# A first stage worked by pairs of row tiles instead of all eight at once

## The chip, the cores and the metric

The kernel runs on one core of a Trainium2 chip. The metric is the device time of one execution in microseconds (us); three executions of the kernel before are known, and one more was profiled.

## The reference, cut to what matters

Two transformer blocks follow one another. Only the head of the first matters here: the latent and the context tokens (256 each, 1024 wide) are normalised, scaled and shifted by a modulation that comes from two vectors through a big matrix, and projected.

```python
def _ada(x, g, shift, scale):
    return rmsnorm(x, g) * (1.0 + scale) + shift

m_l = (jax.nn.silu(c) @ mod_w + mod_b)[:, None, :]       # mod_w: 1024 x 6144
m_c = jax.nn.silu(c_ctx) @ mod_w + mod_b
sh1_l, sc1_l, g1_l, sh2_l, sc2_l, g2_l = jnp.split(m_l, 6, axis=-1)
p_lat = _ada(x, norm1, sh1_l, sc1_l) @ w_in               # w_in: 1024 x 3328
p_ctx = _ada(ctx, norm1, sh1_c, sc1_c) @ w_in
```

Columns 0 to 1023 of the modulation are the shift and 1024 to 2047 the scale of this norm.

## The kernel before, in words

Everything is held transposed: 8 row tiles of 128 features by 512 tokens (256 latent, 256 context). `first_stage` (from line 2128) goes from the inputs to the product with `l0_w_in`; the stage after it starts when all engines have left it. The weights come in slots of 256 columns (1024 KB). The modulation takes its first 8 slots (0 to 3 are the shift, 4 to 7 the scale of two row tiles each), `w_in` takes 13, q = 0 to 12, through a ring of four buffers.

Each slot of the modulation goes through three engines (class Modulation, lines 402 to 475): `add` on TensorE (line 443) multiplies the slot by the two silu vectors, `copy` on ScalarE (line 451) takes the sums out of the PSUM bank into one buffer, and `fold` on TensorE (line 456) turns them into columns. There is one bank and one buffer, so add, copy and fold of a slot come one after another. `bias` (line 466) and `gain` (line 473) on VectorE then make shift and scale of all 8 row tiles at once.

The order of the work is written out by hand, engine by engine, with semaphores:

- SyncE (SP, from 2157) fetches constants, x and ctx, then 8 modulation slots through the ring, each from the fifth on waiting for the add of the slot that held its buffer (2164), then the first four slots of `w_in`, each again behind an add (2167).
- GpSimd (POOL, from 2178) issues 24 small fetches at once (2191, 2197). ScalarE (ACT) issues 31 fetches of small parameter rows, 13 ahead of its first computation (2268) and 18 behind it (2274).
- TensorE (PE, from 2202) transposes the tokens when all of them are in, feature tile by feature tile (2219); then come adds, folds, and 8 matmuls against ones that sum the squares (2208); the parameter rows are transposed (2233); behind the last fold come the products: for q = 0 row tile by row tile (2239), then slot by slot. A product is three matmuls (549, 550, 551) of 512 columns, since each operand is split into a high and a low part; a slot has 2 halves (m) by 8 row tiles (kt) by 3, so 48 matmuls.
- ScalarE squares the row tiles (2277), takes the inverse root over all partitions (2284, 2285), shifts and scales the odd row tiles (2294), makes the high parts of all (2299) and of the weights (522), and later takes the results out of PSUM (2306).
- VectorE (DVE) copies the transposed tokens out of PSUM (2331), multiplies by the root (2335), copies the parameter columns (2339), shifts and scales the even tiles (2325), and makes the low parts of the tiles (2356) and of the weights (529).

Of the kernel before, what the change touches and what calls it, by code (L numbers as in the profile page):

```python
# [34 lines left out]
P = 128  # L35
# [2092 lines left out]
def first_stage(net, mod, w_in):  # L2128

    nc, ins, n_first = net.nc, net.ins, mod.FIRST
    rows = net.PT[:, 31, 0:3 * P].rearrange("p (g m) -> p g m", m=P)
    tokens = net.PT[:, 0:2 * NCH, :].rearrange("p t m -> p (t m)").rearrange("p (t d) -> p t d", d=D)
    square, rstd, total = net.PT[:, 8:16, :], net.PT[:, 30, :], net.ps[6][:, :]
    HT, HR, OR = net.HT[:, :, :], net.HR[:, :, :], net.OR[:, :, :]
    parts = ((0, 0), (1, LAT))
    by_act = (1, 3, 5, 7)
    everything = slice(0, TOK)
    mod.spent(0, n_first - 1)  # L2140
    with Stage(net, "first") as st:
        const_in, c_in, rows_in, x_in, late_in = (st.sem("const_in"), st.sem("c_in"), st.sem("rows_in"), st.sem("x_in"),
                                                  st.sem("late_in"))
# [3 lines left out]
        squared, summed, rstd_ready, normed, aff_ready = (st.sem("squared"), st.sem("summed"), st.sem("rstd_ready"),  # L2147
                                                          st.sem("normed"), st.sem("aff_ready"))
# [4 lines left out]
        n_rows = sum(len(t) for t in ROWS) - 2  # L2153
        part = Part(net, st, "in0", w_in, Operand(OR, HR), banks=6)

        @st.sync
        def _(sp):
            sp.dma_start(net.CONST[:, 0:C_OVER], ins["const_1"][:, 0:C_OVER]).then_inc(const_in, 16)
            for n, name in enumerate(("x", "ctx")):
                for t in range(2):  # L2160
                    sp.dma_start(tokens[:, 2 * n + t, :], ins[name][0, P * t:P * t + P, :]).then_inc(x_in, 16)
# [12 lines left out]
            part.fetch_all(sp, None)  # L2174
            sp.wait_ge(late_in, 48)

        @st.gpsimd
        def _(pool):
# [14 lines left out]
            pool.wait_ge(zeroed, 2)  # L2193
# [8 lines left out]
        def _(pe):  # L2202
            ident = net.const(C_IDENT)

            def squares(some):
                for t in some:
                    pe.wait_ge(squared, t + 1)
                    last = nc.tensor.matmul(total, net.const(C_ONES), square[:, t, :], start=(t == 0), stop=(t == KT - 1))
                return last
# [4 lines left out]
            pe.wait_ge(x_in, 64)  # L2214
            for f in range(KT):
                if f >= 6:
                    pe.wait_ge(copied, f - 5)
                for t in range(4):
                    last = nc.tensor.transpose(net.ps[f % 6][:, P * t:P * t + P],
                                               tokens[:, t, P * f:P * f + P], ident)  # L2220
                last.then_inc(turned, 1)
            pe.wait_ge(c_ready, 2)
            mod.add(pe, 0, 0)
            squares(range(4))
            mod.add(pe, 1, 0)
            squares(range(4, KT)).then_inc(summed, 1)
            mod.add(pe, 2, 0)
            mod.add(pe, 3, 0)
            pe.wait_ge(rows_in, 16 * n_rows)
            pe.wait_ge(copied, 6)  # L2230
            for g, tile in enumerate(ROWS):
                r = sum(count for _, count in tile)
                nc.tensor.transpose(net.ps[3 + g][:, 0:r], rows[0:r, g, :], ident[0:r, 0:r]).then_inc(rows_turned, 1)
            for n in range(4, n_first):
                mod.add(pe, n, 0)
            mod.fold(pe, n_first - 1, 0)
            for m in range(2):
                part.ready(pe, 0, m)
            for kt in range(KT):
                pe.wait_ge(split_ready, kt + 1)  # L2240
                for m in range(2):
                    step = part.passes(0, m, kt, everything)
                    if kt == KT - 1:
                        step.then_inc(part.used, 1)
            for q in range(1, part.total):
                for m in range(2):
                    part.half(pe, q, m, everything)

        @st.scalar
        def _(act):  # L2250
# [7 lines left out]
            def fetch_rows(some):  # L2258
                for g, r, name, count in some:
# [4 lines left out]
                    act.dma_start(into, a.rearrange("(t p) -> t p", p=P)).then_inc(c_in if g == 0 and r < 16 else rows_in, 16)  # L2264
# [3 lines left out]
            fetch_rows(places[:13])  # L2268
# [5 lines left out]
            fetch_rows(places[13:])  # L2274
            for t in range(KT):
                act.wait_ge(copied, t + 1)
                act.activation(square[:, t, :], net.XT[:, t, :], ACT.Square).then_inc(squared, 1)
                if t == 3:
                    mod.copy(act, 0)
            load_log_exp(net, act)  # L2280
            mod.copy(act, 1)
            mod.copy(act, 2)
            act.wait_ge(summed, 1)
            link(act.activation(rstd, total, ACT.Ln, scale=1.0 / D, bias=net.eps(EPS)))
            act.activation(rstd, rstd, ACT.Exp, scale=-0.5).then_inc(rstd_ready, 1)
            for n in range(3, n_first):
                mod.copy(act, n)
            act.wait_ge(aff_ready, 1)
            for t in range(KT):
                if t in by_act:  # L2290
                    act.wait_ge(normed, t + 1)
                    for j, at in parts:
                        h = HT[:, t, at:at + LAT]
                        act.activation(h, h, ACT.Identity, scale=net.AFF[:, 0, t, j:j + 1],
                                       bias=net.MOD[:, t, j:j + 1]).then_inc(shifted_by_act, 1)
                    act.wait_ge(shifted_by_act, 2 * (t // 2) + 2)
                else:
                    act.wait_ge(shifted_by_dve, t // 2 + 1)
                act.activation(OR[:, t, :], HT[:, t, :], ACT.Copy).then_inc(high_ready, 1)
                if t in (0, 5):  # L2300
                    highs(t // 5)
            for q in range(part.total):
                highs(q + 2)
# [3 lines left out]
                if q == 0:  # L2307
# [4 lines left out]
        def _(dve):  # L2312
# [7 lines left out]
            def shift(t):  # L2320
                if t in by_act or t >= KT:
                    return
                for j, at in parts:
                    h = HT[:, t, at:at + LAT]
                    step = nc.vector.tensor_scalar(h, h, net.AFF[:, 0, t, j:j + 1], net.MOD[:, t, j:j + 1],
                                                   ALU.mult, ALU.add)
                step.then_inc(shifted_by_dve, 1)

            for f in range(KT):
                dve.wait_ge(turned, f + 1)  # L2330
                nc.vector.tensor_copy(net.XT[:, f, :], net.ps[f % 6][:, :]).then_inc(copied, 1)
# [4 lines left out]
            for g, tile in enumerate(ROWS):  # L2336
                r = sum(count for _, count in tile)
                dve.wait_ge(rows_turned, g + 1)
                nc.vector.tensor_copy(net.PAR[:, P * g:P * g + r], net.ps[3 + g][:, 0:r]).then_inc(cols_ready, 1)
            dve.wait_ge(cols_ready, 3)  # L2340
# [6 lines left out]
            link(mod.bias(dve, (0, n_first - 1), 0, n_first - 1))  # L2347
            mod.gain(0, 0).then_inc(aff_ready, 1)
            dve.wait_ge(aff_ready, 1)
            dve.wait_ge(normed, KT)  # L2350
            shift(0)
            for t in range(KT):
                if t % 2 == 0:
                    shift(t + 2)
                dve.wait_ge(high_ready, t + 1)
                nc.vector.tensor_tensor(HR[:, t, :], HT[:, t, :], OR[:, t, :].bitcast(F32),
                                        ALU.subtract).then_inc(split_ready, 1)
                if t in (0, 5):
                    lows(t // 5)
            lows(2)  # L2360
            dve.wait_ge(smalls_in, 16 * (6 + 5 + 1 + 4 + 8))
            skip = net.HEADROW[:, 32:40].rearrange("p (t h) -> p t h", h=2)
            for h in range(2):
                nc.vector.tensor_copy(net.DSKIP[64 * h:64 * h + 64, :], skip[64 * h:64 * h + 64, :, h])
            lam = net.LAMROW[:, :, :].rearrange("p (a b) d -> p a b d", b=2)
            link(nc.vector.tensor_tensor(lam[:, :, 0, :], lam[:, :, 0, :], lam[:, :, 1, :], ALU.mult))
# [1632 lines left out]
```

## Time and profile before

| what | us |
|---|---|
| three executions | 2080.92, 2082.36, 2089.46 |
| their median | 2082.36 |
| the profiled execution | 2075.71 |
| its span, first to last instruction | 2073.8 |
| mean granted TensorE clock, share of full | 0.965 |
| TensorE matmul busy in the span | 1892.9 (91%) |
| VectorE busy | 1189.5 (57%) |
| ScalarE busy | 835.3 (40%) |

The first stage is the first tenth of the span. In the profile, times are counted from the start of the span; an idle time in square brackets is that of the engine just before the instruction, with what ended it. The clock column is the share of full speed that TensorE was granted: 1.00 is 2.4 GHz and 0.50 is 1.2 GHz.

### The profile page before, as it was taken

What the parts mean: (1) busy time and instruction counts of PE and PEld (TensorE: products, weight loads), DVE (VectorE), ACT (ScalarE), POOL (GpSimd) and SP (SyncE); (2) the same over time, 40 slices, a digit from 0 to 9 for tenths busy, and PEclk for the clock granted to TensorE, in tenths of its full rate; (3) what the DMA queues carried; (4) which work ended last, traced back from release to release, by engine and by line L of the source; (5) the groups of instructions that cost most, each with busy time, mean ns of one, the idle gap of its engine ahead of it and who ended that gap; (6) DMA issues with size and microseconds to landing.
All of it is one profiled execution on the core that took longest, in us unless ns stands there. A gap on an engine that the chain in (4) does not pass through costs nothing. (4 is left out here: it accounts for less than half of the span.)

```text
span 2073.8 us, 42164 instructions
## 1 busy us (share of the span) xinstructions
PE 1892.9 (91%) x18200; PEld 1650.4 (80%) x18200; DVE 1189.5 (57%) x1995; ACT 835.3 (40%) x1532; POOL 281.8 (14%) x341
## 2 busy tenths in 40 slices
PE   5998887879779999999999789999979999979997
PEld 3887545867758888888988779999779999769997
DVE  3322856456555742453466778855667756667753
ACT  3321564324232421222243645634464445454432
POOL 2000300503304000001300420112021002021001
PEclk9999987997999999999999999999999999989998
DMA  9331862011052222322331055555225546225543
GB/s 317 101 102 63 278 208 82 4 46 61 5 161 72 95 94 89 102 90 93 102 119 45 7 179 165 187 191 182 89 82 183 183 156 206 86 82 163 187 160 102
DMA packets 249003, 255.04 MB, mean 123 GB/s; under 512 B 6914, under 2 KB 247186, under 8 KB 248690
## 3 DMA queue, kind: packets, MB, share of 16 engines
q1 hardware_dynamic: 247344, 251.19, 37.8%
q8 instruction: 144, 2.36, 0.5%
q0 software_dynamic: 864, 0.98, 0.2%
q14 instruction: 41, 0.34, 0.1%
q10 hardware_dynamic: 610, 0.18, 0.0%
HBM read 251.28 MB, written 1.05 MB: 122 GB/s over the span
## 5 line engine op out<-in xcount | busy, mean ns | idle before, releaser
L529 DVE TENSOR_TENSOR RING_rounded<-RING,SC_rounded 128x1024 fp32r<-128x1024 f32 (+2 forms) x390 | 460.8, 1224 | 281.4 <-ACT SC_rounded L522 280.9
L549 PE MATMUL bank<-OT_rounded,SC_rounded 128*128 128x256 f32 (+1 forms) x1808 | 573.0, 317 | 15.8 <-DVE HT_rounded L1113 6.8
L550 PE MATMUL bank<-HT_rounded,SC_rounded 128*128 128x256 f32 (+1 forms) x1808 | 569.5, 315 | 0.0
L551 PE MATMUL bank<-OT_rounded,RING_rounded 128*128 128x256 f32 (+1 forms) x1808 | 567.3, 314 | 0.0
L522 ACT ACTIVATE SC_rounded<-RING 128x1024 fp32r<-128x1024 f32 (+2 forms) x390 | 372.2, 1006 | 327.2 <-DMA RING<-in_l_mlp_w 187.1
L549 PEld LDWEIGHTS bank<-OT_rounded,SC_rounded 128*128 128x128 f32 x1808 | 341.4, 189 | 44.6 <-DVE HT_rounded L1113 7.6
L551 PEld LDWEIGHTS bank<-OT_rounded,RING_rounded 128*128 128x128 f32 x1808 | 341.1, 189 | 25.4
L550 PEld LDWEIGHTS bank<-HT_rounded,SC_rounded 128*128 128x128 f32 x1808 | 341.3, 189 | 22.4
L549 PE MATMUL bank<-PT_rounded,SC_rounded 128*128 128x256 f32 (+1 forms) x896 | 277.7, 310 | 4.7 <-DVE RING_rounded L529 4.7
L550 PE MATMUL bank<-PT_rounded,SC_rounded 128*128 128x256 f32 (+1 forms) x896 | 276.7, 309 | 0.0
L551 PE MATMUL bank<-PT_rounded,RING_rounded 128*128 128x256 f32 (+1 forms) x896 | 276.0, 308 | 0.0
L549 PEld LDWEIGHTS bank<-PT_rounded,SC_rounded 128*128 128x128 f32 x896 | 168.5, 188 | 16.6 <-DVE RING_rounded L529 6.0
L551 PEld LDWEIGHTS bank<-PT_rounded,RING_rounded 128*128 128x128 f32 x896 | 168.3, 188 | 10.7
L550 PEld LDWEIGHTS bank<-PT_rounded,SC_rounded 128*128 128x128 f32 x896 | 168.4, 188 | 9.5
L550 PE MATMUL bank<-OT_rounded,SC_rounded 128*128 128x256 f32 (+1 forms) x336 | 101.4, 302 | 0.0
L549 PE MATMUL bank<-HT_rounded,SC_rounded 128*128 128x256 f32 (+1 forms) x272 | 84.3, 310 | 15.3 <-DVE OT_rounded L1464 6.6
L3163 DVE TENSOR_TENSOR SC<-SC,bank 128x512 f32<-128x512 f32 (+1 forms) x80 | 51.3, 683 | 63.1 <-PE bank L3057 62.5
L795 DVE SCALAR_TENSOR_TENSOR XT<-bank,MOD,XT 128x256 f32<-128x256 f32 x48 | 21.4, 479 | 113.5 <-PE bank L551 113.5
L551 PE MATMUL bank<-HT_rounded,RING_rounded 128*128 128x256 f32 (+1 forms) x272 | 83.2, 306 | 0.0
L775 ACT ACTIVATE PT<-bank 128x512 f32<-128x512 f32 x32 | 18.9, 598 | 123.8 <-PE bank L551 123.8
L549 PEld LDWEIGHTS bank<-HT_rounded,SC_rounded 128*128 128x128 f32 x272 | 52.6, 193 | 19.0 <-DVE RING_rounded L529 12.2
L550 PEld LDWEIGHTS bank<-OT_rounded,SC_rounded 128*128 128x128 f32 x336 | 64.7, 193 | 2.3
(535 smaller groups left out, 2733.3 us busy)
## 6 DMA issues: line engine op xcount, KB each, us to landing
RING<-in_l_mlp_w SPq DMA_DIRECT2D x64, 1024.0 KB, 5.3
RING<-in_l_mod_w SPq DMA_DIRECT2D x48, 1024.0 KB, 7.1
RING<-in_w_ffn_in SPq DMA_DIRECT2D x44, 1024.0 KB, 5.1
RING<-in_l_w_in SPq DMA_DIRECT2D x25, 1024.0 KB, 5.4
RING<-in_w_ffn_out SPq DMA_DIRECT2D x16, 768.0 KB, 4.5
RING<-in_w_in SPq DMA_DIRECT2D x10, 1024.0 KB, 5.4
RING<-in_w_ffn_out SPq DMA_DIRECT2D x16, 640.0 KB, 4.1
RING<-in_l_w_out SPq DMA_DIRECT2D x8, 1024.0 KB, 7.1
```

The source lines that it names most:

```text
L522: act.activation(net.high4(s, m)[:, 0:self.w.kts[s], :], net.ring_half(net.RING, s, m, self.w.kts[s]), ACT.Copy).then_inc(self.high_ready, 1)
L529: net.nc.vector.tensor_tensor(low, whole, net.high4(s, m)[:, 0:self.w.kts[s], :].bitcast(F32), ALU.subtract).then_inc(self.split_ready, 1)
L549: net.nc.tensor.matmul(bank[:, tokens], high, x_high, start=start, stop=False)
L550: net.nc.tensor.matmul(bank[:, tokens], high, x_low, start=False, stop=False)
L551: return net.nc.tensor.matmul(bank[:, tokens], low, x_high, start=False, stop=stop)
L775: act.activation(hidden.whole[:, 2 * q + m, :], part.bank(q, m)[:, :], ACT.Relu).then_inc(part.taken, 1)
L795: return nc.vector.scalar_tensor_tensor(into, bank[:, tokens], net.MOD[:, gate + tile, j:j + 1], into, ALU.mult, ALU.add)
L3163: nc.vector.tensor_tensor(inv, inv, bank, ALU.subtract).then_inc(doubled, 1)
```

## The change

The work of the stage is cut into four pairs of row tiles. The modulation slots come in the order 0, 4, 1, 5, 2, 6, 3, 7, so that shift and scale of a pair are there after two slots; they land in three buffers of their own in PT and no longer in the ring, and `w_in` 0 is fetched behind the second, `w_in` 1 behind the sixth, `w_in` 2 and 3 behind the last. Shift, scale, normal row tiles and their parts are made pair by pair. TensorE runs the first two slots of `w_in` over each pair as it comes, and from q = 2 on whole slots. The tokens are transposed as each token tile arrives, and copied when all are there; the sums of squares are taken along the tokens by ScalarE, and four matmuls spread the roots over the partitions. The 24 small fetches of POOL wait for the last add, 16 of ACT's rows are fetched behind its `highs(3)`, and their two transposes stand behind q = 8 and q = 9.

```diff
-    square, rstd, total = net.PT[:, 8:16, :], net.PT[:, 30, :], net.ps[6][:, :]
+    slots = [n for p in range(n_first // 2) for n in (p, n_first // 2 + p)]
+    landing = [net.PT[:, 16 + 4 * n:20 + 4 * n, :].rearrange("p t m -> p (t m)") for n in range(3)]
...
-    mod.spent(0, n_first - 1)
+    by_pairs = 2
+    copy_order = [6, 7, 0, 1, 2, 3, 4, 5]
...
-            for n in range(n_first):
-                if n >= SLOTS:
-                    sp.wait_ge(mod.summed, n - SLOTS + 1)
-                mod.fetch(sp, n)
-            for s in range(SLOTS):
-                sp.wait_ge(mod.summed, n_first - SLOTS + s + 1)
+            for k, n in enumerate(slots):
+                if k >= 3:
+                    sp.wait_ge(mod.summed, k - 2)
+                sp.dma_start(landing[k % 3].rearrange("p (t m) -> p t m", m=SW), mod.views[0][n]).then_inc(slot_in[k % 3], 16)
+                if k in (1, 5):
+                    net.fetch(sp, w_in, 0, k // 4)
+            for s in (2, 3):
                 net.fetch(sp, w_in, 0, s)
...
+            pool.wait_ge(zeroed, 2)
+            pool.wait_ge(mod.summed, n_first)
             for into, of in small:
...
+            def products(q, kts):
+                for m in range(2):
+                    if kts[0] == 0:
+                        part.ready(pe, q, m)
+                    for kt in kts:
+                        pe.wait_ge(split_ready, kt + 1)
+                        step = part.passes(q, m, kt, everything)
...
+            for t in range(NCH):
+                pe.wait_ge(x_in[t], 16)
+                for f in range(KT):
+                    if t == 0 and f == 6:
+                        pe.wait_ge(c_ready, 2)
+                    last = nc.tensor.transpose(net.ps[f][:, P * t:P * t + P], tokens[:, t, P * f:P * f + P], ident)
...
+            pe.wait_ge(copied, 2)
+            add(0)
+            pe.wait_ge(root_ready, 1)
+            for t in range(NCH):
+                last = nc.tensor.matmul(spread[:, P * t:P * t + P], roots[:, t:t + 1].to_broadcast([P, P]), ident,
+                                        start=True, stop=True)
...
+            add(1)
...
+            turn_rows(0, net.ps[5])
+            pe.wait_ge(rstd_ready, 1)
+            fold(0)
+            fold(1)
+            products(0, (0, 1))
+            add(2)
+            fold(2)
+            add(3)
+            fold(3)
+            pe.wait_ge(cols_ready, 1)
+            products(0, (2, 3))
+            add(4)
+            fold(4)
+            add(5)
+            fold(5)
+            products(0, (4, 5))
+            products(1, (0, 1))
+            add(6)
+            products(1, (2, 3))
+            fold(6)
+            add(7)
+            products(1, (4, 5))
+            fold(7)
+            for q in range(by_pairs):
+                products(q, (6, 7))
+            for q in range(by_pairs, part.total):
...
-            for t in range(KT):
-                act.wait_ge(copied, t + 1)
-                act.activation(square[:, t, :], net.XT[:, t, :], ACT.Square).then_inc(squared, 1)
...
+            for t in range(NCH):
+                act.wait_ge(x_in[t], 16)
+                link(act.activation(square, tokens[:, t, :], ACT.Square, accum_out=sums[:, t:t + 1]))
+            link(act.activation(roots, sums, ACT.Ln, scale=1.0 / D, bias=net.eps(EPS)))
+            act.activation(roots, roots, ACT.Exp, scale=-0.5).then_inc(root_ready, 1)
+            copy(0)
+            act.wait_ge(root_spread, 1)
+            act.activation(rstd, spread, ACT.Copy).then_inc(rstd_ready, 1)
+            copy(1)
+            operand(0)
+            highs(0)
+            copy(2)
+            copy(3)
+            operand(1)
+            copy(4)
+            copy(5)
+            operand(2)
+            highs(1)
+            copy(6)
+            copy(7)
+            operand(3)
+            highs(2)
+            highs(3)
+            fetch_rows(places[n_now:])
...
+            operand(0)
+            lows(0)
+            operand(1)
+            operand(2)
+            lows(1)
+            operand(3)
+            lows(2)
+            lows(3)
```

The last eight added lines are VectorE's. There `operand(p)` waits for both folds of the pair, makes its shift (2 small operations) and scale (1), shifts and scales the even tile and makes both low parts; on ScalarE `operand(p)` waits for that scale, shifts and scales the odd tile in two halves and makes both high parts. `copy(k)` waits for add k and for fold k - 1.

## Rows read from the trace of the kernel before

**Rows 1.** Windows: stretch, its length, busy of PE, PEld, DVE, ACT, POOL, clock, DMA, GB/s.
```profile
0.00:14.02 14.02, 0.25 (x1) 0.18 (x1) 0.00 (x0) 1.53 (x3) 13.48 (x30) 1.00 0.91 258
32.74:43.11 10.37, 7.87 (x95) 4.58 (x87) 5.85 (x16) 1.92 (x5) 0.00 (x0) 1.00 1.07 348
43.11:48.44 5.33, 0.00 (x0) 0.03 (x1) 4.80 (x9) 4.04 (x6) 0.00 (x0) 0.66 1.10 349
48.44:72.36 23.92, 23.92 (x96) 19.19 (x97) 13.99 (x23) 14.09 (x23) 0.00 (x0) 0.93 0.45 138
72.36:195.75 123.39, 123.37 (x529) 98.90 (x527) 21.26 (x18) 30.25 (x40) 0.00 (x0) 1.00 0.22 69
```

**Rows 2.** Timeline: start, length, engine, line; from the last add to the products.
```profile
42.03 0.38 ACT L451 ACTIVATE SC<-bank 128x256 f32<-128x256 f32 x1 [2.19 <-PE bank L443]
42.46 0.61 PE L456 MATMUL bank<-CONST,SC 128*128 128x2 f32 x4 [0.50 <-ACT SC L451]
43.11 0.19 DVE L466 TENSOR_TENSOR MOD<-bank,PAR 128x32 f32<-128x32 f32 x1 [4.49 <-PE bank L456]
43.55 1.38 DVE L2325 TENSOR_SCALAR HT<-HT,AFF,MOD 128x256 f32<-128x256 f32 x4
44.91 1.99 ACT L522 ACTIVATE SC_rounded<-RING 128x1024 fp32r<-128x1024 f32 x2
45.98 2.36 DVE L529 TENSOR_TENSOR RING_rounded<-RING,SC_rounded 128x1024 fp32r<-128x1024 f32 x2 [0.26 <-ACT SC_rounded L522]
46.80 1.08 ACT L2294 ACTIVATE HT<-HT,MOD,AFF 128x256 f32<-128x256 f32 x2
47.91 1.15 ACT L2299 ACTIVATE OT_rounded<-HT 128x512 fp32r<-128x512 f32 x2
48.44 0.77 PE L549 MATMUL bank<-OT_rounded,SC_rounded 128*128 128x512 f32 x1 [5.37 <-DVE RING_rounded L529]
48.58 0.69 DVE L2356 TENSOR_TENSOR HT_rounded<-HT,OT_rounded 128x512 fp32r<-128x512 f32 x1 [0.23 <-ACT OT_rounded L2299]
```

**Rows 3.** Timeline, the start of the stage.
```profile
5.97 1.28 ACT L2272 ACT_TABLE_LOAD   x1 [5.97 <-issue]
6.35 0.27 ACTq L2264 DMA_DIRECT2D PT<-in_l_subln  x1
7.26 0.25 ACT L2272 ACTIVATE SC<-bank 128x8 f32<-128x8 f32 x2
15.18 0.69 DVE L2331 COPY XT<-bank 128x512 f32<-128x512 f32 x1 [15.18 <-PE bank L2219]
16.03 0.69 DVE L2331 COPY XT<-bank 128x512 f32<-128x512 f32 x1 [0.16 <-PE bank L2219]
```

**Rows 4.** Groups by line, 0 to 195 us: count, busy us, mean ns, idle before.
```profile
L2335 DVE TENSOR_TENSOR HT<-XT,PT 128x512 f32<-128x512 f32 x8 | 4.9, 683 | 12.0 <-ACT PT L2285 12.0
```

**Rows 5.** Timeline, one round of add, copy and fold.
```profile
34.09 1.07 PE L443 MATMUL bank<-RING,SC 128*32 128x256 f32 x16
35.23 0.39 ACT L451 ACTIVATE SC<-bank 128x256 f32<-128x256 f32 x1 [1.73 <-PE bank L443]
35.67 0.61 PE L456 MATMUL bank<-CONST,SC 128*128 128x2 f32 x4 [0.51 <-ACT SC L451]
36.20 1.07 PE L443 MATMUL bank<-RING,SC 128*32 128x256 f32 x16
```

**Rows 6.** Windows of TensorE alone, quarters of a us: busy, clock, DMA, GB/s.
```profile
44.75:45.00 0.25, 0.00 (x0) 0.61 1.02 324
51.50:51.75 0.25, 0.25 (x2) 0.73 1.23 456
208.50:208.75 0.25, 0.25 (x4) 0.79 1.10 348
```

**Rows 7.** Timeline of later stages: after an idle time, and a round at half clock.
```profile
196.73 3.13 PE L2394 MATMUL bank<-PT,CONST 128*128 128x256 f32 x12 [1.00 <-PEq L193]
208.01 3.20 PE L2470 MATMUL bank<-PT 64*128 64x512 f32 x8 [3.90 <-PEq L193]
468.49 1.01 PE L456 MATMUL bank<-CONST,SC 128*128 128x2 f32 x4 [0.50 <-ACT SC L451]
469.44 1.94 PE L443 MATMUL bank<-RING,SC 128*32 128x256 f32 x16
```

**Rows 8.** DMA issues, 0 to 250 us: count, KB each, us to landing.
```profile
RING<-in_l_w_in SPq DMA_DIRECT2D x13, 1024.0 KB, 5.3
```

More of the change, by code:

```diff
@@ L2134, in first_stage @@
     tokens = net.PT[:, 0:2 * NCH, :].rearrange("p t m -> p (t m)").rearrange("p (t d) -> p t d", d=D)
-    square, rstd, total = net.PT[:, 8:16, :], net.PT[:, 30, :], net.ps[6][:, :]
+    square, rstd = net.PT[:, 8:10, :].rearrange("p t m -> p (t m)"), net.PT[:, 30, :]
+    sums, roots = net.SC[:, 8960:8964], net.SC[:, 8964:8968]
+    spread, sections = net.ps[6][:, :], net.ps[6][:, 0:4 * n_first].rearrange("p (k n) -> p k n", n=2)
+    slots = [n for p in range(n_first // 2) for n in (p, n_first // 2 + p)]
+    landing = [net.PT[:, 16 + 4 * n:20 + 4 * n, :].rearrange("p t m -> p (t m)") for n in range(3)]
     HT, HR, OR = net.HT[:, :, :], net.HR[:, :, :], net.OR[:, :, :]
     parts = ((0, 0), (1, LAT))
-    by_act = (1, 3, 5, 7)
     everything = slice(0, TOK)
-    mod.spent(0, n_first - 1)
+    by_pairs = 2
+    copy_order = [6, 7, 0, 1, 2, 3, 4, 5]
     with Stage(net, "first") as st:
-        const_in, c_in, rows_in, x_in, late_in = (st.sem("const_in"), st.sem("c_in"), st.sem("rows_in"), st.sem("x_in"),
-                                                  st.sem("late_in"))
+        const_in, c_in, late_in = st.sem("const_in"), st.sem("c_in"), st.sem("late_in")
+        x_in, slot_in = [st.sem(f"x{t}_in") for t in range(NCH)], [st.sem(f"slot{n}_in") for n in range(3)]
+        rows_in = [st.sem(f"rows{g}_in") for g in range(2)]
         zeroed, c_turned, c_ready, turned, copied = (st.sem("zeroed"), st.sem("c_turned"), st.sem("c_ready"),
@@ L2152, in first_stage @@
         smalls_in = net.smalls_in
-        n_rows = sum(len(t) for t in ROWS) - 2
+        n_late_rows = sum(len(t) for t in ROWS[1:])
         part = Part(net, st, "in0", w_in, Operand(OR, HR), banks=6)
@@ L2203, in _, with add, fold, turn_rows @@
             ident = net.const(C_IDENT)
[L2205 to L2209, printed above, removed]
+            def add(k):
+                pe.wait_ge(slot_in[k % 3], 16 * (k // 3 + 1))
+                if k:
+                    pe.wait_ge(mod.copied, k)
+                for i in range(2):
+                    for j in range(4):
+                        kt, group = 4 * i + j, slice(32 * j, 32 * j + 32)
+                        last = nc.tensor.matmul(mod.sums[group, :], mod.c[:, kt, :], landing[k % 3][:, SW * kt:SW * kt + SW],
+                                                start=(i == 0), stop=(i == 1))
+                last.then_inc(mod.summed, 1)
+            def fold(k):
+                pe.wait_ge(mod.copied, k + 1)
+                if k % 2 == 0 and k:
+                    pe.wait_ge(aff_ready, k // 2)
+                for m in range(2):
+                    last = nc.tensor.matmul(sections[:, 2 * k + m, :], mod.rows[:, P * m:P * m + P],
+                                            net.const(C_FOLD, 2), start=True, stop=True)
+                last.then_inc(mod.folded, 1)
+            def turn_rows(g, bank):
+                r = sum(count for _, count in ROWS[g])
+                nc.tensor.transpose(bank[:, 0:r], rows[0:r, g, :], ident[0:r, 0:r]).then_inc(rows_turned, 1)
+            def products(q, kts):
+                for m in range(2):
+                    if kts[0] == 0:
[3 more added lines that the diff above has]
+                        step = part.passes(q, m, kt, everything)
+                    if kts[-1] == KT - 1:
+                        step.then_inc(part.used, 1)
             pe.wait_ge(const_in, 16)
@@ L2221, in _ @@
                 last.then_inc(turned, 1)
             pe.wait_ge(c_ready, 2)
[L2223 to L2245, printed above, removed]
+            pe.wait_ge(copied, 2)
@@ L2263, in fetch_rows, with copy, operand @@
                     into = rows[r:r + count, g, :]
-                    act.dma_start(into, a.rearrange("(t p) -> t p", p=P)).then_inc(c_in if g == 0 and r < 16 else rows_in, 16)
+                    act.dma_start(into, a.rearrange("(t p) -> t p", p=P)).then_inc(
+                        c_in if g == 0 and r < 16 else rows_in[min(g, 1)], 16)
+            def copy(k):
+                act.wait_ge(mod.summed, k + 1)
+                if k:
+                    act.wait_ge(mod.folded, k)
+                act.activation(mod.rows, mod.sums, ACT.Copy).then_inc(mod.copied, 1)
+            def operand(p):
+                act.wait_ge(aff_ready, p + 1)
+                t = 2 * p + 1
+                act.wait_ge(normed, t + 1)
+                for j, at in parts:
+                    h = HT[:, t, at:at + LAT]
+                    act.activation(h, h, ACT.Identity, scale=net.AFF[:, 0, t, j:j + 1],
+                                   bias=net.MOD[:, t, j:j + 1]).then_inc(shifted_by_act, 1)
+                act.wait_ge(shifted_by_dve, p + 1)
+                act.activation(OR[:, t - 1, :], HT[:, t - 1, :], ACT.Copy).then_inc(high_ready, 1)
+                act.wait_ge(shifted_by_act, 2 * p + 2)
+                act.activation(OR[:, t, :], HT[:, t, :], ACT.Copy).then_inc(high_ready, 1)
             places = [(g, sum(c for _, c in tile[:n]), name, count)
                       for g, tile in enumerate(ROWS) for n, (name, count) in enumerate(tile)]
-            fetch_rows(places[:13])
+            n_now = len(ROWS[0])
+            fetch_rows(places[:n_now])
             act.wait_ge(c_turned, 1)
@@ L2285, in _ @@
[L2285 to L2301, printed above, removed]
+            load_log_exp(net, act)
@@ L2318, in lows, with take_rows, modulate @@
                         part.low(dve, q, m)
-            def shift(t):
-                if t in by_act or t >= KT:
-                    return
+            def take_rows(g, bank):
+                r = sum(count for _, count in ROWS[g])
+                dve.wait_ge(rows_turned, g + 1)
+                nc.vector.tensor_copy(net.PAR[:, P * g:P * g + r], bank[:, 0:r]).then_inc(cols_ready, 1)
+            def modulate(p):
+                dve.wait_ge(mod.folded, 2 * p + 2)
+                b, n1 = COL["l0_mod_b"], COL["l0_norm1"] + 2 * p
+                wide = lambda at: net.PAR[:, at:at + 2].unsqueeze(2).to_broadcast([P, 2, 2])
+                nc.vector.tensor_tensor(net.MOD[:, 2 * p:2 * p + 2, :], sections[:, 4 * p:4 * p + 2, :], wide(b + 2 * p), ALU.add)
+                link(nc.vector.tensor_tensor(net.MOD[:, 8 + 2 * p:10 + 2 * p, :], sections[:, 4 * p + 2:4 * p + 4, :],
+                                             wide(b + 8 + 2 * p), ALU.add))
+                nc.vector.scalar_tensor_tensor(net.AFF[:, 0, 2 * p:2 * p + 2, :], net.MOD[:, 8 + 2 * p:10 + 2 * p, :], 1.0,
+                                               wide(n1), ALU.add, ALU.mult).then_inc(aff_ready, 1)
+                dve.wait_ge(aff_ready, p + 1)
@@ L2327, in shift @@
                 step.then_inc(shifted_by_dve, 1)
-            for f in range(KT):
-                dve.wait_ge(turned, f + 1)
-                nc.vector.tensor_copy(net.XT[:, f, :], net.ps[f % 6][:, :]).then_inc(copied, 1)
+                for t in (2 * p, 2 * p + 1):
+                    dve.wait_ge(high_ready, t + 1)
+                    nc.vector.tensor_tensor(HR[:, t, :], HT[:, t, :], OR[:, t, :].bitcast(F32),
+                                            ALU.subtract).then_inc(split_ready, 1)
@@ L2332, in _ @@
+            dve.wait_ge(turned, NCH)
+            for f in copy_order:
+                nc.vector.tensor_copy(net.XT[:, f, :], net.ps[f][:, :]).then_inc(copied, 1)
+            take_rows(0, net.ps[5])
+            dve.wait_ge(cols_ready, 1)
             dve.wait_ge(copied, KT)
@@ L2346, in _ @@
             nc.vector.tensor_scalar(net.DER[:, 32:33], net.par("l0_subln"), 1.0 - LAM_INIT, None, ALU.mult)
[L2347 to L2366, printed above, removed]
-            nc.vector.tensor_reduce(net.LAM[:, 0:2], lam[:, :, 0, :], AX_X, ALU.add).then_inc(lam_sums, 1)
-            for q in range(1, part.total):
-                lows(q + 2)
-                if q == 1:
+            for q in range(part.total):
+                if q >= 2:
+                    lows(q + 2)
+                if q == 5:
+                    dve.wait_ge(smalls_in, 16 * (6 + 5 + 1 + 4 + 8))
+                    skip = net.HEADROW[:, 32:40].rearrange("p (t h) -> p t h", h=2)
+                    for h in range(2):
+                        nc.vector.tensor_copy(net.DSKIP[64 * h:64 * h + 64, :], skip[64 * h:64 * h + 64, :, h])
+                    lam = net.LAMROW[:, :, :].rearrange("p (a b) d -> p a b d", b=2)
+                    link(nc.vector.tensor_tensor(lam[:, :, 0, :], lam[:, :, 0, :], lam[:, :, 1, :], ALU.mult))
+                    nc.vector.tensor_reduce(net.LAM[:, 0:2], lam[:, :, 0, :], AX_X, ALU.add).then_inc(lam_sums, 1)
+                elif q == 7:
                     dve.wait_ge(lam_exp, 1)
```

50 lines of the change are left out of this document (23 added, 27 removed).

## The prediction

> **What bounds the stage now.** I read the windows by stage first. Until 43.11 us nothing of the product runs; TensorE starts it at 48.44 us and is then busy without a gap to 195.75 us [rows 1, 2]. So the stage ends when TensorE has worked off 13 slots, and what lies ahead of 72.36 us, where q = 2 starts, decides everything: from there 11 slots of 48 matmuls take 123.39 us, 0.2337 us a matmul, before and after the change. The prediction is therefore the shift of one moment, **the start of q = 2**.
>
> Next the timeline, for why the product starts so late. The eight modulation slots arrive at a DMA rate of 348 GB/s [rows 1], so one slot of 1.05 MB takes 3.0 us, and the last fold starts at 42.46 us. From there VectorE, ScalarE and VectorE hand on to each other up to the first product 6.0 us later [rows 2]. Last the clock: it falls to half at about 44.9 us, with TensorE idle since 43.1, and rises again at about 51.6 us [rows 6]. The 96 products of q = 0 and 1 thus take 23.92 us where 96 x 0.2337 = 22.4 us would do at full speed: **one fall of the clock costs 1.5 us** there.
>
> **The new front, to the first product.** ScalarE issues 15 rows of parameters, the 15th (`l0_subln`) ending at 6.6 us [rows 3]; a table load of 1.28 and silu of 0.25 follow, so `c_ready` comes at about 8.2 us. TensorE's sixth transpose of the first token tile is the last it may do before that. The 26 left take 0.85 / 4 = 0.21 us each, from the step between two copies [rows 3]: 5.5 us, with the tail a start of the copies at 14.2 us (15.18 before). Eight copies of 0.69 end at 19.7; row transpose and parameter copy add some 0.8; eight multiplications of 4.9 / 8 = 0.61 us [rows 4] end at 25.4. The new squares lie beside this: four of 128x1024 for which the nearest row is 1.0 us (two in 1.99) [rows 2]; the accumulated output could cost nothing or double them, so they end between 13.6 and 17.6 us; I take the low end, since it adds one value a row. TensorE asks for the root at 16.7 (two copies 1.4, add 1.1), and what it makes of it is needed only at 20.5. The spread, four matmuls at the price of a transpose, 0.85 us, lies under the copies too, even at twice that.
>
> Then pair 0: modulation 0.65 (three small steps at the 0.22 between lines 466, 473 and 2325, which is 43.55 - 43.11 for two), ScalarE's two shifts 1.08 and two high parts 1.15, one weight high part 1.0, its low part 2.36 / 2 = 1.2 [rows 2], hops 0.2: first product at **30.7 us, 17.7 earlier** than 48.44. The start could lie 2.5 us earlier, if silu does not hold the transposes up and they follow the arrival of the tokens, or 2 later, if ctx comes no earlier than now (fetched between 1.2 and 14 us, among POOL's 24 small fetches which fill most of 13.5 us) [rows 1]; I keep the middle.
>
> **From there to q = 2.** A round of add, copy and fold takes 36.20 - 34.09 = 2.11 us [rows 5], two of them 4.2. Between the second fold of a pair and its first product lie three small steps 0.65, two shifts 1.1, the first high part 0.58, a low part 0.69 [rows 2] and hops of 0.3: 3.3 us in which TensorE, whose order is fixed, stands still. At full clock:
>
> - 12 products of pair 0: 2.8, to 33.5
> - slots 2 and 3: 4.2; wait 3.3; 12 products 2.8: to 43.8
> - slots 4 and 5: 4.2; wait 3.3; 24 products 5.6: to 56.9
> - add, 12 products, fold, twice: 8.9 (copies lie beside products); wait 3.3; 24 products 5.6: to 74.7
>
> So q = 2 starts at 74.7 in place of 72.36: **+2.4 us**. The 44.0 us after the first product hold the same 96 products as the 23.9 before, but also 11 us of adds, copies and folds that lay under the DMA before, and 9.9 us of waits. The gain of 17.7 is eaten.
>
> **The clock** comes on top. TensorE idles about 9 us ahead of the first product, its second fold ending near 21.6, longer than the 5.3 us that ended in half clock [rows 1, 6]: 1.5 us, sure. The three waits of 3.3 us lie between an idle time of 1.0 us after which it stayed at full speed and one of 3.9 after which it fell, at 208.6 [rows 6, 7]. They are nearer to the upper one; as the fall came there only 0.6 us after work had begun again, I take two of three: 3.0 us, with 0 and 4.5 as ends. That is 4.5 in all. The Trainium skill, "TensorE: Matmul & The Clock Gate", section "HAM oscillation — how this bites in real kernels", describes a kernel whose bursts of matmuls between waits each started at half clock, and advises doing all K tiles of a piece before waiting; the change cuts K in four. By that rule all three waits bring a fall, and the sum below would be 2.4 + 6.0 + 0.4 = +8.8 us, 2091.2. The trace agrees in that both idle times above 3.5 us ended in one.
>
> **The rest.** Two transposes of rows between slots of products: at most 0.2 us each by the step of rows 3, so 0.4. The DMAs are covered: slot 5 is asked for when add 2 is done (about 34.6), 5.3 us to landing [rows 8], needed at 46; slots 6 and 7 follow 3.0 us apart with `w_in` 1 between and are needed at 57 and 62; `w_in` 2 and 3 land near 57 and are needed at 69. Without that cover each slot would add up to 3.0 us. POOL's 24 fetches start behind the last add (about 62) and end some 13 us later; VectorE asks for them in its turn q = 5, behind 108 us. ScalarE's 16 fetches, 0.3 to 1 us each, stand before its takes of q = 0; q = 3 waits for the first take, 11.2 us behind q = 2: covered unless they come to over 13 us. VectorE's waits for the row transposes in turns 8 and 9 hold up only low parts needed a slot later. Nothing after the stage changes but by its start.
>
> **Sum:** 2.4 + 4.5 + 0.4 = +7.3 us, so 2083.0 for the profiled execution's 2075.71 (span 2073.8). That execution lies 6.7 below the median of the runs shown; on the median, 2082.36, it gives **2089.7**.
>
> **Rivals.**
> *Half clock through the pairs* (slower): bursts of 12 products between waits never bring the clock back until the block of 24. At 468 us this kernel ran such rounds at half speed, add 1.94 and fold 1.01 us in place of 1.07 and 0.61 [rows 5, 7]. For 24 products (0.20 more each) and four rounds (1.27 more each) 9.8 us, 1.5 at the last wait: 2.4 + 9.8 + 1.5 + 0.4 = +14.1, 2096.5. It decides where the clock is still at half in slot 3's add. Against it: the adds at 32 to 43 us kept full clock [rows 1].
> *No fall at the short waits*: 2.4 + 1.5 + 0.4 = +4.3, 2086.7; for it, that the other falls need only a little less idleness than 3.9.
> *Short waits* (faster): if ScalarE and VectorE have the pair's tiles ready without the 3.3 us, 4.3 - 9.9 = -5.6, 2076.8. Against it: the scale that opens each pair hangs on its own second fold.
> *The pairs don't overlap anything*, the DMA being too late: each late slot +3.0; against it the 4 to 11 us of slack above.
>
> **Numbers.** About 0.5%, 10.4 us, is what a measurement can tell from no change. Forecast (two falls of three, some us either way) 0.45; no fall at the waits 0.22; half clock throughout 0.22; short waits 0.06; late slots and others 0.05. The forecast's unknown ends (front -2.5 to +2, clock 1.5 less or more) bring it over +10.4 in some 1 of 8, half clock in 4 of 5, late slots in about half: slower 0.26. Faster by over 0.5% would need over 15 us of the list above gone, more than all waits: 0.05, mostly for the scatter of the runs (2080.92 to 2089.46). Same 0.69. The range goes from the case without falls less its front and some scatter, 2079, to half clock plus 2, 2099.
>
> **What would show it.** Right: first product near 31 us; three idle times of TensorE of about 3.3 us behind folds 3, 5 and 7; q = 2 starting at 75 to 82 us; from there 0.234 us a matmul. Clock rows after each wait decide between the cases. Wrong: q = 2 before 70 us, or TensorE waiting in its adds for a DMA.

## The result: slower by 0.3%, and the profile after

| | before | after |
|---|---|---|
| median of 20 executions each | 2087.26 us | 2093.91 us |
| ratio, with its 95% interval | | 1.0033 (1.0021 to 1.0046) |
| profiled execution | 2075.71 us | 2096.65 us |
| its span | 2073.8 us | 2094.8 us |
| q = 2 starts | 72.36 us | 79.86 us |
| the next stage's first fetch | 196.70 us | 204.41 us |

The ratio is 6.9 us on 2087. The two spans differ by 21 us, but only the first 7.7 of these are there when the stage ends; the execution profiled before was a quick one, as the experiments show.

The windows of the changed kernel, cut at its own steps; the columns are those of [rows 1].

```profile
18.25:23.87 5.62, 1.31 (x9) 1.17 (x9) 5.11 (x9) 0.38 (x1) 0.00 (x0) 0.91 1.10 349
23.87:28.72 4.85, 0.00 (x1) 0.00 (x1) 3.70 (x10) 4.02 (x6) 0.00 (x0) 0.50 0.64 202
28.72:33.69 4.97, 4.97 (x12) 3.66 (x12) 1.08 (x1) 0.00 (x0) 0.00 (x0) 0.56 0.00 0
33.69:40.96 7.27, 3.29 (x41) 1.90 (x41) 1.96 (x7) 2.90 (x6) 0.00 (x0) 0.93 0.67 203
40.96:46.35 5.39, 5.39 (x12) 3.82 (x12) 0.46 (x1) 0.00 (x0) 0.00 (x0) 0.50 0.93 312
46.35:53.71 7.36, 3.46 (x41) 1.91 (x40) 1.87 (x7) 3.15 (x7) 0.00 (x0) 0.96 0.71 221
53.71:60.99 7.28, 7.28 (x25) 5.55 (x25) 2.91 (x3) 1.64 (x2) 0.00 (x0) 0.77 1.09 367
60.99:72.60 11.61, 8.72 (x65) 6.37 (x64) 1.93 (x7) 3.16 (x7) 5.54 (x11) 1.00 0.32 68
72.60:79.86 7.26, 7.26 (x25) 5.76 (x25) 5.47 (x9) 5.12 (x7) 7.26 (x14) 0.76 0.70 89
79.86:203.25 123.39, 123.39 (x531) 99.03 (x529) 22.85 (x26) 30.45 (x41) 0.00 (x1) 1.00 0.24 75
```

Read it from below. The last row spans the same 123.39 us as its counterpart in [rows 1] by choice, so its length says nothing by itself. The last product of the stage does; here it is in the profile before and in the one after:

```profile
195.33 0.40 PE L551 MATMUL bank<-OT_rounded,RING_rounded 128*128 128x512 f32 x1
203.04 0.40 PE L551 MATMUL bank<-OT_rounded,RING_rounded 128*128 128x512 f32 x1
```

From q = 2 to its start it is 122.97 us before and 123.18 after: 0.2 more, in which the two row transposes lie, and otherwise nothing changed. The rows with 12 or 25 products alternate with rows of adds and folds, in which TensorE is busy for less than half of the time (for three quarters in 60.99:72.60, which holds 24 products too). At 0.2337 us a matmul 12 products need 2.8 us and 24 need 5.6; they took 4.97, 5.39, 7.28 and 7.26, and the clock column of the same rows says why: 0.56, 0.50, 0.77, 0.76.

The timeline of TensorE shows the waits, with the fold ahead of each:

```profile
19.62 0.61 PE L2228 MATMUL bank<-CONST,SC 128*128 128x2 f32 x4 [0.53 <-ACT SC L2325]
28.72 0.80 PE L549 MATMUL bank<-OT_rounded,SC_rounded 128*128 128x512 f32 x1 [8.49 <-DVE RING_rounded L529]
...
37.38 0.61 PE L2228 MATMUL bank<-CONST,SC 128*128 128x2 f32 x4 [0.50 <-ACT SC L2325]
40.96 0.77 PE L549 MATMUL bank<-OT_rounded,SC_rounded 128*128 128x512 f32 x1 [2.98 <-DVE HT_rounded L2419]
...
50.22 0.61 PE L2228 MATMUL bank<-CONST,SC 128*128 128x2 f32 x4 [0.50 <-ACT SC L2325]
53.71 0.79 PE L549 MATMUL bank<-OT_rounded,SC_rounded 128*128 128x512 f32 x1 [2.89 <-DVE HT_rounded L2419]
...
69.21 0.50 PE L2228 MATMUL bank<-CONST,SC 128*128 128x2 f32 x4
72.60 0.50 PE L549 MATMUL bank<-OT_rounded,SC_rounded 128*128 128x512 f32 x1 [2.89 <-DVE HT_rounded L2419]
```

Behind the folds 1, 3, 5 and 7 TensorE stands idle for 8.49, 2.98, 2.89 and 2.89 us, and each time VectorE's low part ends the wait: of the weights (line 529) the first time, of a row tile (line 2419) in the others. What was one chain of 6.0 us between last fold and first product [rows 2] is now run through four times.

The quarter-microsecond windows of TensorE in which the clock changes; columns as in [rows 6]:

```profile
22.75:23.00 0.25, 0.00 (x0) 0.72 1.08 344
33.00:33.25 0.25, 0.25 (x2) 0.80 0.00 0
39.75:40.00 0.25, 0.00 (x0) 0.85 0.79 238
46.75:47.00 0.25, 0.25 (x11) 0.99 0.00 0
53.50:53.75 0.25, 0.04 (x1) 0.66 1.16 373
57.00:57.25 0.25, 0.25 (x3) 1.00 1.08 340
74.00:74.25 0.25, 0.25 (x3) 0.62 0.51 39
77.25:77.50 0.25, 0.25 (x2) 0.56 0.28 37
```

The clock falls four times, once for each wait, and each time it comes back only in the products that follow or, after the second wait, in the add behind them. The last fall comes at 74.0 us, with TensorE at work again for 1.4 us.

The front of the stage, from the timeline:

```profile
7.77 0.25 ACT L2347 ACTIVATE SC<-bank 128x8 f32<-128x8 f32 x2
13.37 4.87 DVE L2424 COPY XT<-bank 128x512 f32<-128x512 f32 x8 [13.37 <-PE bank L2254]
13.84 0.18 ACT L2352 ACTIVATION_READ_ACCUMULATOR PT<-PT 128x1 f32 x1
14.76 1.07 PE L2219 MATMUL bank<-PT,SC 128*32 128x256 f32 x16 [1.43 <-DVE XT L2424]
19.05 4.91 DVE L2430 TENSOR_TENSOR HT<-XT,PT 128x512 f32<-128x512 f32 x8
```

The copies start at 13.37 us, 1.8 earlier than in [rows 3]. The eight take 4.87 us, 0.61 each: with all banks full none waits for TensorE, and a copy starts before the record of the one ahead (0.68 us) has ended. The squares with their accumulated output are done at 14.0 us and hold nobody up.

### The profile page after: what moved, and what is told of

Its sections match the earlier page's. It is cut to its first block and busy times, and to the rows that moved or that the text cites. A ratio compares the mean times of both kernels' runs of the same rounds, so it can differ in the third digit from the quotient of the medians.

```text
span 2094.8 us, 42192 instructions
## 1 busy us (share of the span) xinstructions
PE 1903.6 (91%) x18192; PEld 1660.1 (79%) x18192; DVE 1189.1 (57%) x2005; ACT 834.8 (40%) x1533; POOL 280.0 (13%) x341
## 3 DMA queue, kind: packets, MB, share of 16 engines
q8 instruction: 144, 2.36, 0.5%
```

## The experiments

The theory after the result: the modulation's adds and folds stand in TensorE's fixed order behind the products of the pair before, so every pair waits for its own operand chain, and in each wait the clock falls. The rival: ScalarE and VectorE set the pace of the pairs, TensorE only follows, and slow matmuls fill time in which nothing else could be done. The first four kernels tell them apart.

**Fillers in the waits.** Products, adds and folds keep their order.

```diff
+            def filler(count):
+                for _ in range(count):
+                    nc.tensor.matmul(net.ps[4][:, :], ident, net.CONST[:, 0:512], start=True, stop=True)
...
             fold(1)
+            filler(9)
             products(0, (0, 1))
```

and `filler(3)` behind folds 3, 5 and 7.

> The changed kernel, with filler matmuls (a constant times constants, into a bank nobody reads) in TensorE's waits: 9 ahead of the first product, 3 behind each of folds 3, 5 and 7, some 0.86 us each. Theory (clock): the three waits and the long one let the clock fall, which costs 2.1 + 2.6 + 1.2 + 1.6 + 1.6 us in products and one add, about 8 together less a little for fillers that overrun; without falls q = 2 starts at 72.0 to 73.0 us in place of 79.9, and the ratio to the kernel before is 0.999 to 1.001. Rival (operands): the products follow the arrival of the row tiles, and the slow matmuls only fill time in which the next tile is not there; q = 2 stays at 79 to 80 us, ratio 1.003.

Ratio 0.9979 (0.9962 to 0.9996). The ends of the last two waits in its timeline, and the window in which the clock fell once more:

```profile
52.03 0.50 PE L549 MATMUL bank<-OT_rounded,SC_rounded 128*128 128x512 f32 x1 [0.21 <-DVE HT_rounded L2427]
69.44 0.50 PE L549 MATMUL bank<-OT_rounded,SC_rounded 128*128 128x512 f32 x1 [0.21 <-DVE HT_rounded L2427]
...
37.75:38.00 0.25, 0.25 (x1) 0.95 1.08 385
```

The products behind the third wait start at full speed (0.50 in place of 0.79 for the first one), and those behind the last keep it, where the changed kernel lost it at 74.0 us. In the profile 24 products take 69.44 to 75.14 us, when q = 2 starts: 5.7 us in place of 7.26. From the first product (30.16) to there it takes 45.0 us against 79.86 - 28.72 = 51.1. So **the falls of the clock cost time and did not fill idle time**; the rival is out. The start missed what was expected by over 2 us, as the transposed tokens came 1.0 us later in this execution and the fillers overran, by about 0.5 us in the first wait and 0.9 in the second: the clock fell in both, the second time at 38.0 us, with the filler ahead of the second pair already running. So that fall needed no long wait behind the adds and folds. The ratio is lower than the stage explains; more on that below.

**All products of q = 0 and 1 behind the last fold.**

```diff
-            products(0, (0, 1))
-            add(2)
...
+            for k in range(2, n_first):
+                add(k)
+                fold(k)
             pe.wait_ge(cols_ready, 1)
-            products(0, (2, 3))
...
             for q in range(by_pairs):
-                products(q, (6, 7))
+                products(q, range(KT))
```

> The changed kernel with TensorE's products of q = 0 and 1 all behind the last fold, so nothing of the pairs is multiplied early; the other engines keep their order. Theory (TensorE's fixed order holds the modulation up): adds and folds run on as their copies allow, the last fold comes at about 45 us in place of 69, the 96 products follow without a wait, and q = 2 starts at 69.5 to 70.5 us, earlier than in either kernel; ratio 0.998 to 0.9995. Rival (ScalarE and VectorE set the pace of the pairs, TensorE only follows): the last fold stays near 69 us, the products come behind it, q = 2 at about 92 us, ratio 1.009.

Ratio 0.9998 (0.9982 to 1.0014). In its timeline:

```profile
22.66 1.93 PE L2219 MATMUL bank<-PT,SC 128*32 128x256 f32 x16 [2.36 <-DMA PT<-in_l_mod_w]
...
46.27 1.93 PE L2219 MATMUL bank<-PT,SC 128*32 128x256 f32 x16
48.70 1.01 PE L2228 MATMUL bank<-CONST,SC 128*128 128x2 f32 x4 [0.50 <-ACT SC L2310]
49.58 0.77 PE L549 MATMUL bank<-OT_rounded,SC_rounded 128*128 128x512 f32 x1
```

The last fold starts at 48.70, not at 69.2: the fixed order of TensorE had held the modulation up by 20 us. q = 2 starts at 73.60, 6.3 us earlier than in the changed kernel. So multiplying the pairs early, in this order, was worth less than nothing. But the fold comes 4 us later than I expected and q = 2 3 us later (69.5 to 70.5 forecast). The clock falls at 22.3 us, in the wait of 2.36 us for the third modulation slot, and stays at half to 53.0 us: an add takes 1.93 and a fold 1.01 us, the prices of [rows 7]. Six rounds of add, copy and fold did not bring it back; the products did, 3.4 us after the first of them. Two of the folds also waited for ScalarE's copies (4.15 and 2.98 us); how the 4 us divide between the two causes was not separated.

**Adds and folds one pair ahead of the products.**

```diff
-            products(0, (0, 1))
-            add(2)
-            fold(2)
-            add(3)
-            fold(3)
...
+            add(2)
+            fold(2)
+            add(3)
+            fold(3)
+            add(4)
+            pe.wait_ge(cols_ready, 1)
+            products(0, (0, 1))
+            fold(4)
+            add(5)
+            products(0, (2, 3))
+            fold(5)
+            add(6)
+            products(1, (0, 1))
+            fold(6)
+            add(7)
+            products(1, (2, 3))
+            fold(7)
```

Then pairs (4, 5) and (6, 7) for both slots; ScalarE's copies 2 to 4 and its `highs(1)` move forward to match, and VectorE's `lows(1)` one place.

> The changed kernel with add and fold of the modulation run about one pair ahead of the products, ScalarE's copies moved forward to match: products of one pair fill the time in which the next pair's operand is made. Theory (fixed order, waits and the clock that falls in them): no wait of 2.9 us is left behind folds 3, 5 and 7, q = 2 starts at 57 to 61 us, 12 to 15 us earlier than before and some 20 earlier than in the changed kernel; ratio 0.993 to 0.9945. Rival (ScalarE and VectorE set the pace): the waits only move to other places, q = 2 at 75 us or later, ratio 1.001 or more.

Ratio **0.9936** (0.9911 to 0.9960). Its windows:

```profile
19.90:30.31 10.41, 7.42 (x57) 3.58 (x56) 9.13 (x20) 4.74 (x8) 0.00 (x0) 0.59 1.10 349
30.31:47.30 16.99, 16.99 (x116) 12.89 (x113) 6.45 (x13) 7.47 (x14) 2.52 (x5) 0.95 1.09 357
47.30:58.50 11.20, 11.20 (x50) 9.06 (x50) 7.46 (x15) 7.73 (x11) 10.29 (x20) 1.00 0.88 136
```

From the first product at 30.31 us TensorE has no gap, and q = 2 starts at 58.6 us, 13.8 us earlier than before. The first product is 1.6 us later than in the changed kernel, since three adds and two folds now stand ahead of it, most of them at half clock (0.59). The waits did not move elsewhere: ScalarE and VectorE could have kept up all along.

**GpSimd's small fetches at the start again**, by taking out `pool.wait_ge(mod.summed, n_first)`.

> The changed kernel with GpSimd's 24 small fetches issued at the start again. Theory A (the DMA engines hold the tokens up): the last token tile lands at about 13.9 us as in the kernel before, its transposes end at 15.7, the copies start there in place of 13.4, and q = 2 comes 2.4 us later, at about 82.3; ratio 1.0045. Theory B (silu holds the transposes up, the fetches are free): copies still at 13.4 us, q = 2 at 79.9, ratio 1.0033.

Ratio 1.0056 (1.0036 to 1.0076). Its timeline:

```profile
8.88 4.26 PE L2253 MATMUL bank<-CONST,PT 128*128 128x128 f32 x18 [2.04 <-ACT SC L2346]
13.64 1.97 PE L2253 MATMUL bank<-CONST,PT 128*128 128x128 f32 x8 [0.50 <-DMA PT<-in_ctx]
15.65 4.87 DVE L2423 COPY XT<-bank 128x512 f32<-128x512 f32 x8 [15.65 <-PE bank L2253]
19.00 1.94 PE L2218 MATMUL bank<-PT,SC 128*32 128x256 f32 x16 [3.38 <-DMA PT<-in_l_mod_w]
34.88 0.80 PE L549 MATMUL bank<-OT_rounded,SC_rounded 128*128 128x512 f32 x1 [8.54 <-DVE RING_rounded L529]
```

The copies start when theory A said (15.65 for 15.7), but not by the tokens alone. Of the 2.3 us the wait for the last token tile is 0.5; silu let the transposes go on 0.8 later (8.88 in place of 8.08), and 26 of them took 6.2 us in place of 5.25. And the price is more than the 2.3 us there: the first modulation slot lands later as well, add 0 starts at 19.0 in place of 14.76, and the first product comes 6.2 us later. q = 2 starts at 84.88 (82.3 expected), the next stage's first fetch is at 209.43, 5.0 us later than in the changed kernel. Deferring those fetches is a part of the change that paid; its intervals and those of the changed kernel overlap, the profiles don't.

**The filler kernel's missing time.** Its stage ended at 199.69 us, 3.0 later than before, and yet its ratio was below 1. I ran it again with fewer fillers (7, 2, 3, 3), beside the third experiment and the changed kernel themselves.

> The first experiment once more with fewer fillers (7, 2, 3, 3), because its time fell by more than its first stage did: that stage ended 3.0 us later than in the kernel before, its ratio was 0.9979. Theory (only the first stage differs, the rest scattered): the stage ends 1 to 4 us later than before, ratio 1.000 to 1.002. Rival (the fillers make something behind the first stage faster): ratio again near 0.998, and the rest of the program, from the end of the stage to the end of the span, shorter than 1877 to 1890 us, which it took in the profiles of both kernels.

> The third experiment once more, for its interval. Theory: the first stage ends 13 to 14 us earlier than before, ratio 0.992 to 0.995. Rival (its time was a chance of few runs): ratio above 0.996.

> The changed kernel once more, beside the others on the same chip. Theory (the first stage decides): its end at 203 to 206 us, ratio 1.002 to 1.005. Rival (the rest of the program decides): another ratio with the same end of the stage.

| kernel | next stage's first fetch | ratio |
|---|---|---|
| fewer fillers | 198.71 | 0.9982 (0.9967 to 0.9997) |
| one pair ahead, again | 183.12 | 0.9923 (0.9901 to 0.9945) |
| changed kernel, again | 204.99 | 1.0031 (1.0017 to 1.0044) |

The order one pair ahead and the changed kernel repeat. The fillers again come out lower than their stage says: 3.8 us below no change, with a stage that ends 2.0 us later than in the profile before. So I profiled the kernel before again, three times, and the kernel with fewer fillers once more.

> The kernel before itself, profiled again, because its profiled execution (2075.71) lies 11.5 us under the median of its 20 runs, and the experiments with fillers came out some 5 us faster than their first stage explains. Theory: the scatter lies behind the first stage; that stage ends at 196 to 198 us again, the rest takes 1885 to 1891 us. Rival: the first stage of the kernel before scatters itself, since its clock can fall in the adds and folds of 20 to 43 us in other executions; it ends up to 8 us later than 196.7.

> As the run ahead of it, a second execution: stage end at 196 to 198 us (scatter behind it) or up to 8 us later (scatter in it).

> The kernel before once more, for the scatter of its first stage, which ended at 196.7, 201.4 and 197.3 us so far. Theory (its clock falls at a varying moment among the adds and folds): again between 196.5 and 203 us. Rival (201.4 was a lone case): 196 to 198.

> The kernel with fewer fillers once more: its first stage ended at 198.7 us. Theory (fillers keep the clock and so its scatter away): 197 to 200 us. Rival (it scatters as the kernel before does): up to 203 us.

The kernel before started its next stage at 201.39, 197.32 and 197.13 us, with executions of 2088.48, 2088.57 and 2077.21 us; the filler kernel at 197.84 (2081.40), within what was expected. The first of these executions of before has these windows where its clock changes:

```profile
36.75:37.00 0.25, 0.25 (x5) 0.80 1.04 332
57.25:57.50 0.25, 0.25 (x3) 0.75 0.00 0
```

It fell at 36.8 us, in the middle of the adds, and not at 44.9 behind the last one; the first product came at 52.28 in place of 48.44. So both theories are half right: the first stage of the kernel before can end later (201.39 in one profile of four, 196.70 to 197.32 in the others, mean 198.1), and what lies behind it scatters more: span less stage was 1877.1 us in the first profile of before and 1885.2, 1889.4 and 1878.3 in the others. Against 198.1 the changed kernel (204.41 and 204.99) is 6.6 us later, which agrees with its ratio. For the fillers (mean of three 198.7) 0.6 us later stands against ratios of 0.998, whose intervals end 0.6 and 0.8 us below no change: **that rest stays open**. The profiles give no sign that the fillers make something behind the stage faster: span less stage was 1884.4, 1883.8 and 1881.7 us in theirs, within what the kernel before had. But the four profiled executions of the kernel before have a mean of 2082.5 us, 4.8 below the median of its 20, so its 198.1 may be low as well.

The last profile with fillers also gives the price of the falls by itself. Its clock was back at full at 24.9 us and stayed there:

```profile
29.81 0.50 PE L549 MATMUL bank<-OT_rounded,SC_rounded 128*128 128x512 f32 x1 [0.68 <-DVE RING_rounded L529]
...
67.58 0.50 PE L549 MATMUL bank<-OT_rounded,SC_rounded 128*128 128x512 f32 x1 [0.21 <-DVE HT_rounded L2427]
...
73.29 0.40 PE L549 MATMUL bank<-OT_rounded,SC_rounded 128*128 128x512 f32 x1
```

The last line is the start of q = 2. From fold 3, 5 or 7 to the first product behind it takes 3.50, 3.50 and 3.39 us, as in the changed kernel (3.58, 3.49 and 3.39): the operands come no sooner. Yet from the first product to q = 2 it is 43.5 us in place of 51.1. **The falls cost 7.7 us** there.

## Why the prediction was right, step by step

The time came out as forecast: 6.9 us by the ratio, against 7.3. The mechanism is the one of the forecast: what is gained at the first product (17.7 us forecast, 19.7 measured) is eaten by modulation, waits and clock. That the sum comes so close is partly luck: the clock cost 3.2 us more than forecast, and the front and the waits 3.1 less.

- **Front.** First product at 28.72 us (29.18 in the second profile) where I had 30.7. The copies cost 0.61 us each and not the 0.69 of [rows 3]: 0.6 us. I had taken the record of one copy for its step; a record is as long in both kernels (0.68 to 0.69), but back to back the records overlap. The copies started 0.8 earlier, as 26 transposes took 5.25 us and followed silu without a gap; and the chain from the last multiplication to the product took 4.8 us for 5.3. The first product lay within the bounds I gave. The fourth experiment shows that the middle I took between "silu decides" and "the DMA decides" was a real choice: the deferred fetches alone are worth 5.0 us.
- **Waits.** 2.98, 2.89 and 2.89 us for 3.3 each: 8.8 in all for 9.9. The first two modulation steps don't wait for each other: they start 0.07 to 0.08 us apart.
- **Modulation and products at full clock.** 43.5 us from first product to q = 2 in the last profile with fillers, less 8.8 of waits, leaves 34.7; I had 44.0 - 9.9 = 34.1. A block of 12 products takes 3.0 us up to the next add, one of 24 5.8, where I had 2.8 and 5.6.
- **Clock.** This is the term that was mis-sized: 4.5 us forecast, 7.7 measured. Against the blocks of that profile it is 4.97 - 3.00 = 2.0, 5.39 - 3.00 = 2.4, 7.28 - 5.80 = 1.5, 7.26 - 5.71 = 1.6, and 0.2 in add 4. Two things were off. I let two of the three waits bring a fall; all three did, in both profiles of the changed kernel. And I priced every fall at the 1.5 us of [rows 1], where the clock came back 3.2 us after the products had begun. In pairs 0 and 1 it came back after 4.4 and 5.8 us, when the block of 12 was nearly or wholly through. The rule that I took from the Trainium skill, "TensorE: Matmul & The Clock Gate", section "HAM oscillation — how this bites in real kernels", a fall at every wait between bursts, told the number of falls better than my own reading between 1.0 and 3.9 us of idle time. But the kernel described there waits some 3 to 5 us each time, and these waits are a little shorter, so this is no test of the page. The sum with 1.5 us a fall was still 1.7 us short of the 7.7 (4 x 1.5 = 6.0).
- **The rest.** The two row transposes between the slots cost 0.2 us together, where I had 0.4. No add waited for a DMA from pair 1 on. ScalarE's deferred fetches and POOL's held nobody up.
- **Rivals.** For half clock throughout the pairs the truth lay between it and the forecast: the clock came back in every block, but in two of them only at its end; beyond the 0.2 us in add 4 it did not reach the rounds of adds, which ran at 2.11 us as forecast. No fall at the waits is out. Short waits did not come, but the third experiment shows that they can be had: the reason I gave against them, that a pair's scale hangs on its own second fold, holds only as long as that fold stands behind the products of the pair before. Late slots are out.
- **The base.** I placed the forecast on a median of three executions, 2082.36; that of 20 is 2087.26. The time of 2093.91 is 4.2 above the number I gave, and the base alone, 4.9 higher, accounts for that.

## What to carry to other kernels

Cutting a stage into pieces lets the first piece start early, but an engine with a written-out order then runs through the whole hand-over chain once per piece; put the next piece's small steps ahead of this piece's big block, so that the block covers the chain. In this kernel that one change of order turned 0.3% lost into 0.6 to 0.8% gained, with the same instructions. Price every wait of some 3 us on TensorE with its half-speed restart, too, and look whether the block behind it is long enough to see the clock come back.

## What the runs showed of the hardware that I had not expected

- Waits of 2.9 to 3.0 us, behind a fold or a round of add, copy and fold, each brought a fall of the clock: all six times in two profiles of the changed kernel, and three more times in the fourth experiment. With fillers in these waits the clock fell at one of them in one profile (38.0 us) and at none in the two others.
- Rounds of add, copy and fold, with TensorE idle for about a quarter of the time, ran at full clock from 32 to 43 us in one execution of the kernel before [rows 1]. In the three others the clock fell while they went on: at 36.8 us, in the middle, and at 42.3 and 42.6 us, at the last fold.
- The same kernel with fewer fillers lost the clock at 21.5 us and had it back for the first product in one execution; in another it lost it at 30.1 us, 1.0 us into the products, and needed 1.6 us more from there to q = 2 (45.0 in place of 43.5).
- The accumulated sum of a 128x1024 square on ScalarE came as an instruction of its own, ACTIVATION_READ_ACCUMULATOR, 0.18 us behind 1.06 us.
- In the fourth experiment add 0 took 1.94 us and the spread after it 2.08, twice their price in the changed kernel (1.07 and 1.16), while the windows still show a granted clock of 1.00. The first change of the clock in that profile is at 27.6 us. Why they were slow is not settled.
